# Down projection of a ConvFFN in three chunks by seven half-size products, with two weight sums made by accumulating transfers

### Which function is being tuned?

```python
up = rmsnorm(x, g_ffn) @ w_up                     # 1024 -> 2 * 2816
a, b = up[..., :D_FF], up[..., D_FF:]
a_ext = jnp.concatenate([conv_hist.astype(a.dtype), a], axis=1)
conv = conv_b + sum(a_ext[:, j:j + T] * conv_w[j] for j in range(CONV_W))
x = x + (jax.nn.silu(conv) * b) @ w_down          # 2816 -> 1024
conv_new = a_ext[:, -(CONV_W - 1):]
...
y = rmsnorm(x, g_final)
```

### Which lines change?

The down projection of the three later chunks is made by the same seven products as the up projection: 7 products of 9 matmuls (3 feature-tile pairs by 3 split terms) per output pair, where there were 8 blocks by halves, that is 72 matmuls. For that, sums of the hidden activations are formed (`hidden_mixed`, with splits of their own), and each product is added to a half row of `x_t` on its own (28 additions of 288 columns per chunk, where there were 8 of 576). A chunk's down projection opens with the first two products of two output pairs before it goes on with the first pair.

In both projections the weight sums `s1` and `s3` are no longer made by VectorE: SyncE loads one block into `landed_sum`, and GpSimd issues a transfer that adds the second block to it as it lands. The block that only these sums use is no longer loaded into the raw tile. `s2` and `s4` stay with VectorE. GpSimd's edge copies move to ScalarE. Hidden activations get a second buffer. Comment and blank lines are left out below.

```diff
+        LANDED_SUM = {"s1": 0, "s3": 1}
+        SUM_HOME = {"s2": 0, "s4": 1}
+        ADDS = [(0, 0, ALU.add), (1, 1, ALU.subtract), (0, 1, ALU.add), (0, 0, ALU.add),
+                (1, 1, ALU.subtract), (0, 1, ALU.add), (1, 0, ALU.subtract)]
+        OPENING = [(0, 0), (0, 1), (1, 0), (1, 1)]
...
-            for d in range(DOWN_PAIRS):
+            for d in range(DOWN_PAIRS if k == 0 else 0):
...
+            if k >= 1:
+                order = OPENING + [(d, q) for d in range(DOWN_PAIRS) for q in range(FACTORS) if (d, q) not in OPENING]
+                SLOTS += [("seven", k, d, q, raws + d, PRODUCTS[q][0]) for d, q in order]
+                raws += DOWN_PAIRS
...
+        def sum_source(n):
+            kind, k, i, _, _, _ = SLOTS[SUM3[n]]
+            f0, nf = CHUNKS[k]
+            w = a["w_up"][0] if kind == "up" else a["w_down"][0, f0 * P:(f0 + nf) * P, :]
+            firsts, seconds = ((f0 + i) * P, DFF + (f0 + i) * P) if kind == "up" else (2 * i * P, (2 * i + 1) * P)
+            return w.rearrange("(m l p) c -> l p m c", l=2, p=P), slice(firsts, firsts + P), slice(seconds, seconds + P)
...
 sync engine:
+            for r in range(2, raws):
+                for n in (0, 1) if r == 2 else (r - DOWN_PAIRS,) if r >= DOWN_PAIRS + 2 else ():
+                    if n >= 2:
+                        sp.wait_ge(slot_lo_ready, SUM3[n - 2] + 1)
+                    w, _, seconds = sum_source(n)
+                    for c in range(2):
+                        sp.dma_start(landed_rows(n, c), w[0, :, :, seconds]).then_inc(weight_landed[n % 2], 16)
                 raw_tile(r)
...
 gpsimd:
-            for f in range(NF):
-                wait_gate(pool, f)
-                for g in range(2):
-                    c = (TP, TE - 2)[g]
-                    ins = nc.gpsimd.tensor_copy(a_last[:, 2 * g:2 * g + 2, f], gate[:, c:c + 2])
-                ins.then_inc(edges_copied, 1)
...
+            for n in range(len(SUM3)):
+                w, firsts, seconds = sum_source(n)
+                pool.wait_ge(weight_landed[n % 2], PLAIN_LANDED + 32 * (n // 2 + 1))
+                for c, (l, which) in enumerate(((1, seconds), (0, firsts))):
+                    pool.wait_ge(sums_landed[c], SUMS_BEFORE + 16 * n)
+                    pool.dma_start(landed_rows(n, c), w[l, :, :, which], accum_op=ALU.add).then_inc(sums_landed[c], 16)
...
 vector engine:
+            def mix_hidden(f, e):
+                dve.wait_ge(hidden_ready, hidden_parts(f) + 1)
+                x, y = hidden_of(f), hidden_of(f + 1)
+                if e % 2 == 0:
+                    minus(hidden_mixed[:, 0], x[:, 0:H], x[:, H:T]).then_inc(hidden_ready, 1)
+                    return
+                link.inc(nc.vector.scalar_tensor_tensor(hidden_mixed[:, 1], hidden_mixed[:, 0], -1.0, x[:, H:T], mult, sub))
+                minus(hidden_mixed[:, 2], x[:, H:T], y[:, H:T])
+                dve.wait_ge(dve_link, link.now)
+                nc.vector.scalar_tensor_tensor(hidden_mixed[:, 3], hidden_mixed[:, 1], -1.0, x[:, 0:H], mult,
+                                               sub).then_inc(hidden_ready, 1)
...
+                elif kind == "seven":
+                    if (e, q) == (0, 0):
+                        low_hidden(f0 + nf - 1, nf - 1)
+                    dve.wait_ge(slot_used, g + 1)
+                    i, j, op = ADDS[q]
+                    x = x_t[:, 2 * e + i, j * H:j * H + H]
+                    nc.vector.tensor_tensor(x, x, seven_bank(e, PRODUCTS[q][2]), op).then_inc(down_taken, 1)
+                    if (e, q) == (0, 0):
+                        low_mixed(f0 + nf - 1, nf - 1)
                     slot_sum(g + AHEAD + 1)
...
 tensor engine:
+            def seven_product(g, d, q, tiles):
+                _, x, b = PRODUCTS[q]
+                first = q in (0, 1, 3)
+                for m in tiles:
+                    for w, y in ((slot_hi, seven_hi), (slot_hi, seven_lo), (slot_lo, seven_hi)):
+                        ins = mm(seven_bank(d, b), w[g % AHEAD][:, m * P:m * P + P], y[:, m, x],
+                                 start=(first and m == 0 and w is slot_hi and y is seven_hi),
+                                 stop=(m == 2 and w is slot_lo), skip_group_check=not first)
...
+                    if q in (2, 4, 5, 6):
+                        added(e, {2: 0, 4: 2, 5: 1, 6: 4}[q])
...
+                    if (e, q) == (0, 2):
+                        seven_product(g, e, q, range(2))
+                        pe.wait_ge(slot_lo_ready, g + 2)
+                        seven_product(g + 1, e, 3, range(2))
+                        pe.wait_ge(hidden_low, hidden_parts(f0 + nf))
+                        seven_product(g, e, q, range(2, 3))
```

More of the change, by code:

```diff
@@ L298, in build @@
         snap = [place(f"snap{c}", [P, H]) for c in range(3)]
-        hidden = place("hidden", [P, T])
-        row_sum = [place(f"row_sum{s}", [P, 4 * P]) for s in range(3)]
+        hidden = [place("hidden0", [P, T])]
+        row_sum = [place(f"row_sum{s}", [P, 4 * P]) for s in range(2)]
         tile_raw = [place("raw0", [P, KT, 2 * P])]
@@ L314, in build @@
         assert here[0] <= at["part_lo"]
+        here[0] = at["whole"]
+        hidden_mixed = place("hidden_mixed", [P, 4, H])
+        assert here[0] <= at["conv_tok"]
+        here[0] = at["part_hi"]
+        seven_hi = place("seven_hi", [P, 3, FACTORS, H], F32R)
+        assert here[0] <= at["up_lo"]
+        here[0] = at["a_hi"]
+        landed_sum = [place(f"landed_sum{c}", [P, 2, 4 * P]) for c in range(2)]
+        seven_lo = place("seven_lo", [P, 3, FACTORS, H], F32R)
+        hidden.append(place("hidden1", [P, T]))
+        assert here[0] <= at["b_hi"]
         here[0] = at["w_raw0"]
@@ L716, in build, with seven_number, adds_before, hidden_parts @@
                 raws += 1
-            for d in range(DOWN_PAIRS):
+            for d in range(DOWN_PAIRS if k == 0 else 0):
                 SLOTS += [("down", k, d, q, raws, (FIRST_DOWN_FACTORS if d == 0 else DOWN_FACTORS)[q]) for q in range(4)]
                 raws += 1
-        FIRST_OF_RAW = [next(g for g, f in enumerate(SLOTS) if f[4] == r) for r in range(raws)] + [len(SLOTS)]
+            if k >= 1:
+                order = OPENING + [(d, q) for d in range(DOWN_PAIRS) for q in range(FACTORS) if (d, q) not in OPENING]
+                SLOTS += [("seven", k, d, q, raws + d, PRODUCTS[q][0]) for d, q in order]
+                raws += DOWN_PAIRS
+        FIRST_OF_RAW = [next(g for g, f in enumerate(SLOTS) if f[4] == r) for r in range(raws)]
+        LAST_OF_RAW = [max(g for g, f in enumerate(SLOTS) if f[4] == r) for r in range(raws)]
+        SLOT_OF = {f[0:4]: g for g, f in enumerate(SLOTS)}
+        SUM3 = [g for g, f in enumerate(SLOTS) if f[5] == "s3"]
+        SUM3.sort(key=lambda g: SLOTS[g][4])
+        def seven_number(g):
+            return SLOTS[g][4] - DOWN_PAIRS
+        def adds_before(k, d):
+            return KT + FACTORS * (DOWN_PAIRS * (k - 1) + d)
+        def hidden_parts(f):
+            return min(f, PLAIN) + 2 * max(0, f - PLAIN)
+        def hidden_of(f):
+            return hidden[0] if f < PLAIN else hidden[(f - PLAIN) % 2]
         def landed_count(r):
-            return sum(32 if SLOTS[FIRST_OF_RAW[n]][0] == "up" else 16 for n in range(r % 2, r + 1, 2))
+            return sum(16 if SLOTS[FIRST_OF_RAW[n]][0] == "down" else 32 for n in range(r % 2, r + 1, 2))
         def up_pair(k, e):
@@ L728, in up_banks, with seven_bank, down_acc @@
         def up_banks(k, e):
-            return ((ps[1][:, 0], ps[1][:, 1], ps[2][:, 0]), (ps[2][:, 1], ps[3][:, 0], ps[3][:, 1]))[(k + e + 1) % 2]
+            return ((ps[1][:, 0], ps[1][:, 1], ps[2][:, 0]), (ps[2][:, 1], ps[3][:, 0], ps[3][:, 1]))[e % 2]
         def up_bank(k, e, b):
             return up_banks(k, e)[b][:, 0:H]
-        def down_acc(k, c):
-            return ps[0] if c == 0 else (ps[3], ps[1])[k % 2]
+        def seven_bank(d, b):
+            if d == 1 and b < 2:
+                return ps[0][:, b, 0:H]
+            return up_banks(1, d)[b][:, 0:H]
+        def down_acc(c):
+            return ps[3 * c]
         def block_rows(g):
@@ L742, in raw_block, with sum_rows, wait_landed_sum, landed_rows @@
             return x[:, l, i]
-        def sum_rows(name):
-            return row_sum[SUM_HOME[name]][:].rearrange("p (m c) -> p m c", c=P)
+        def sum_rows(g, name):
+            n, cols = seven_number(g), slice(0, block_rows(g) // 2 * P)
+            x = landed_sum[n % 2][:, LANDED_SUM[name], cols] if name in LANDED_SUM else row_sum[SUM_HOME[name]][:, cols]
+            return x.rearrange("p (m c) -> p m c", c=P)
+        def wait_landed_sum(engine, g, name):
+            engine.wait_ge(sums_landed[LANDED_SUM[name]], SUMS_BEFORE + 16 * (seven_number(g) + 1))
+        def sum_source(n):
[4 more added lines that the diff above has]
+            return w.rearrange("(m l p) c -> l p m c", l=2, p=P), slice(firsts, firsts + P), slice(seconds, seconds + P)
+        def landed_rows(n, c):
```

(138 more changed lines are left out.)

48 lines of the change are left out of this document (22 added, 26 removed).

### What did one profiled run look like?

How to read it: one execution, slowest core, us unless ns; L and a number is a source line. 1 busy time by engine, 2 the same in 40 slices (tenths; PEclk the granted TensorE clock), 3 DMA queues, 4 the chain that set the end, 5 groups by cost and what they waited for, 6 DMA issues and landing times.

```text
span 862.1 us, 15501 instructions
## 1 busy us (share of the span) xinstructions
PE 828.7 (96%) x5939; PEld 795.3 (92%) x5939; DVE 605.0 (70%) x1118; ACT 437.3 (51%) x793; POOL 142.8 (17%) x246
## 2 busy tenths in 40 slices
PE   5999999999999999999999999999999999999996
PEld 4798988988997899989998989999999999999995
DVE  3787766677665566554767898998469984699733
ACT  5677666646435554333334444665236652366523
POOL 5015566463000002000000100110001100011100
PEclk9999999999999999999999999999999999999999
DMA  6166434226327533120321323333233323332303
GB/s 215 49 223 169 135 94 113 81 74 233 95 73 284 204 98 122 51 73 2 97 74 50 97 74 100 97 100 110 86 89 89 90 89 95 90 98 86 115 24 111
DMA packets 105141, 91.57 MB, mean 106 GB/s; under 512 B 3008, under 2 KB 96406, under 8 KB 104819
## 3 DMA queue, kind: packets, MB, share of 16 engines
q1 hardware_dynamic: 99939, 73.51, 28.1%
q0 software_dynamic: 5136, 17.17, 6.6%
HBM read 81.32 MB, written 9.35 MB: 105 GB/s over the span
## 4 chain that ended last, share of the span: by engine, by line
PE 80%; DVE 11%; ACT 4%; issue 2%; DMA 2%; SPq 0%; DVEq 0%; ACTq 0%
PE ps L2731 23%; PE ps L434 19%; PE ps L2742 15%; PE ps L2381 4%; PE ps L2274 3%; PE ps L2561 3%; PE ps L2617 2%; PE ps L2567 1%; PE ps L2646 1%; PE ps L2667 1%; DVE w_lo L460 1%; PE ps L2361 1%; DMA x_tok<-in_x_sample 1%; DMA w_raw<-in_w_mk 1%; ACT w_hi L455 1%
## 5 line engine op out<-in xcount | busy, mean ns | idle before, releaser
L2731 PE MATMUL ps<-up_lo,slot_hi 128*128 128x288 f32 x504 | 149.2, 296 | 0.0
L2731 PE MATMUL ps<-up_hi,slot_lo 128*128 128x288 f32 x504 | 148.6, 295 | 0.0
L2731 PE MATMUL ps<-up_hi,slot_hi 128*128 128x288 f32 x504 | 148.5, 295 | 0.0
L1076 ACT ACTIVATE slot_hi<-raw 128x512 fp32r<-128x512 f32 (+2 forms) x118 | 64.6, 554 | 79.9 <-PE ps L2742 55.6
L2731 PEld LDWEIGHTS ps<-up_hi,slot_lo 128*128 128x128 f32 x504 | 95.1, 189 | 0.0
L2731 PEld LDWEIGHTS ps<-up_hi,slot_hi 128*128 128x128 f32 x504 | 95.0, 188 | 0.0
L2731 PEld LDWEIGHTS ps<-up_lo,slot_hi 128*128 128x128 f32 x504 | 94.8, 188 | 0.0
L464 DVE TENSOR_TENSOR slot_lo<-raw,slot_hi 128x512 fp32r<-128x512 f32 (+2 forms) x118 | 70.2, 598 | 31.5 <-ACT slot_hi L1076 31.0
L2742 PE MATMUL ps<-part_hi,slot_hi 128*128 128x288 f32 x352 | 75.5, 295 | 1.9 <-DVE x_t L2216 1.5
L2742 PE MATMUL ps<-part_lo,slot_hi 128*128 128x288 f32 x352 | 75.1, 295 | 0.0
L2742 PE MATMUL ps<-part_hi,slot_lo 128*128 128x288 f32 x352 | 75.0, 294 | 0.0
(11 more groups left out here) (408 smaller groups left out, 2078.5 us busy)
## 6 DMA issues: line engine op xcount, KB each, us to landing
raw<-in_w_up SPq DMA_DIRECT2D x36, 512.0 KB, 4.9
raw<-in_w_down SPq DMA_DIRECT2D x12, 768.0 KB, 4.4
w_raw<-in_w_in SPq DMA_DIRECT2D x15, 512.0 KB, 4.1
w_raw<-in_w_o SPq DMA_DIRECT2D x8, 512.0 KB, 4.0
w_raw<-in_w_mq SPq DMA_DIRECT2D x8, 512.0 KB, 4.1
w_raw<-in_w_mo SPq DMA_DIRECT2D x8, 512.0 KB, 4.0
w_raw<-in_w_up SPq DMA_DIRECT2D x8, 512.0 KB, 3.8
w_raw<-in_w_mk SPq DMA_DIRECT2D x6, 512.0 KB, 3.9
```

What stands on the lines that cost most here:

```text
L1076: return nc.scalar.activation(out, x, ACT.Copy, scale=scale)
L2731: ins = mm(up_bank(k, e, b), w[g % AHEAD][:, m * P:m * P + P], y[:, m, x], start=(first and m == 0 and w is slot_hi and y is up_hi), stop= ...
```

### What were the times without the change?

| what | value |
|---|---|
| time, median of 3 (lowest to highest) | 864.05 us (863.15 to 865.03) |
| profiled execution, time / span | 863.93 us / 862.1 us |
| TensorE busy (PE) | 828.7 us, 96% |
| VectorE busy (DVE) | 605.0 us, 70% |
| ScalarE busy (ACT) | 437.3 us, 51% |
| GpSimd busy (POOL) | 142.8 us, 17% |
| DMA queues, share of 16 engines' span | hardware 28.1%, software 6.6% |
| granted TensorE clock, mean | 0.998 |

### Did it help?

New time over old: 1.0078, so slower.

The changed kernel takes 870.75 us (median of four, 869.73 to 871.97) against 864.09 us: ratio 1.0078, 95% interval 1.0060 to 1.0095. It is slower. The page of the changed kernel: the span, busy times, and groups of instructions and of DMA issues in the columns of the page before.

What follows compares the result with a forecast made beforehand. The prediction took TensorE alone to set the pace from about 500 us. 864.05 us less 14.2 for removed matmuls plus 3 of waiting gave 852.9, predicted as 853 us, range 848 to 861.

Steps and rivals of the forecast that it cites:

- 108 matmuls fewer at 0.132 us, 14.2 us off the path: Later chunks' down projections: 63 matmuls for 72 per output pair, 108 removed at 0.132 us, 14.2 us gained on the path.
- VectorE fits, 1.16 us of work in a product of 1.19 us: Down projection: per product of 1.19 us VectorE makes a weight rest, an addition and two sevenths of a sum, 1.16 us.
- 1 us of waiting per chunk, 3 us in all: Changed down projections: VectorE close to full, hidden rests at the start, products awaiting additions; TensorE waits 3 us in all.
- Nothing in the up projection: Up projection: two sums of 0.686 us leave VectorE per feature tile, mixing and splitting add about as much; counted zero.
- Accumulating transfers free, or else the strongest risk: Weight sums: counted zero; rival: sums late, TensorE waits 1 us at each of 30 pairs, 880 us; slower overall 0.14.
- More than a pair's time: Weight sums: an accumulating transfer after a plain load has more than a pair's time to land, so zero cost.

### Why was the prediction wrong?

The prediction was 853 us (848 to 861), faster; the kernel took 870.75 us against 864.09, slower.

**The main cause.** Each of the three changed down projections opens while VectorE and ScalarE still work on the chunk's last feature tile, and that work is longer than the opening. From the last feature's gate to the addition that TensorE waits for, the in-order engines need 12.8 us in a row (709.64 to 722.40 us in the second chunk; 12.6 to 12.7 us in four variants that left the amount of work alone). In that chunk TensorE's last up matmul has already started when the gate does, and until that addition it has six down products of nine matmuls, 54 x 0.132 = 7.1 us. The rest of the 12.8 us it cannot use: it stands 4.0 us in two stops, and a lower clock between them stretches its matmuls by 1.65 us, in which it would otherwise have waited. In the kernel before, TensorE waited in none of these openings. That the amount of work is the cause was shown by cutting it: with the last feature's VectorE work on 8 columns in two chunks, every wait kept, the row took 9.1 us and the chunk fell from 106 to 103.3 us. What the change added to that row (the mixes and the rest of the mixed sums) is only a part: with that alone on 8 columns the row took 11.1 us and the kernel 867.82 us.

**The second cause** is the opening over two pairs: the second pair's raw tile and sum are needed at once, ScalarE waits for them in order (1.7 and 1.4 us in the second chunk), and the gate starts late: level with the first matmul of the down projection, and 1.2 us ahead of it (706.54 for 707.78 us) with the second pair's first two products fed from the first pair's blocks. Taken away alone in this way (868.38 us in all), this brought nothing in the second and third chunk (106.2 and 106.3 us), since the clock took it back; taken away with the other it brought another 2 us, to 101.5 and 101.2 us. Taking both away gave back 4.5 to 4.8 of the 6 us by which such a chunk is longer than it would be without a wait (106.0 against 100.1, that is 104.9 in the kernel before less 36 x 0.132).

**The clock.** Behind a TensorE stop of 2.8 us the granted clock fell to 0.5 of full (1.2 GHz of 2.4); over the next 3.70 us it was 0.54 on average, and the 16 matmuls there took 3.75 us in place of 2.1. The Trainium skill, "TensorE: Matmul & The Clock Gate", section "Part 1: The HAM clock gate", says that "the default state is throttled, and activity releases the throttle"; the trace agrees, with 0.54 over the 3.70 us behind the stop and 1.00 in the 26.6 us of steady matmuls later. Where this stretch lies between the two waits it costs nothing, and where it lies behind the last it costs about 1.5 us (28.0 against 26.5 us for the same 198 matmuls).

Point by point:

- *108 matmuls fewer at 0.132 us, 14.2 us off the path:* right. In the up projection both kernels pass 304 matmuls in 40 us, and with the waits nearly gone (last feature's work cut, second pair fed from the first pair's blocks) two chunks came within 1.1 to 1.4 us of the 100.1.
- *VectorE fits, 1.16 us of work in a product of 1.19 us:* right for the steady part (an addition took 0.451 us where I had estimated 0.45), where TensorE is busy 26.56 of 26.60 us and VectorE 24.63.
- *1 us of waiting per chunk, 3 us in all:* the step that failed. The chunks lost 7.3, 6.0 and 5.9 us, 19 us in all (319.5 us from the first matmul of the three chunks to the last, against 3 x 100.1): 11.7 us by the profile's waits for the additions, matmuls stretched by the lower clock make 1.4 to 1.7 us in each chunk, and the rest lies in smaller gaps. I had weighed VectorE's work per product, a throughput, and put the start of the down projection down as a small extra. There it is a chain, with no way to make up: hidden, mixes, their rounding on ScalarE, their rests, and all additions and weight rests queued behind, with products that wait for an addition one product back.
- *Nothing in the up projection:* right. In 40 us of it TensorE is busy 40.00 us, VectorE 36.0 where it was 38.6; the whole stage took 0.1 to 0.5 us longer than before.
- *Accumulating transfers free, or else the strongest risk:* as a risk wrong, as free nearly right. They land in 5.8 us, and without all 60 of them the kernel took 868.56 us, ratio 1.0059 (1.0041 to 1.0078) where it was 1.0078 (1.0060 to 1.0095). "More than a pair's time" failed in one place, the second pair of an opening: plain load and accumulation, one behind the other, took 8.7 us there.
- *Not seen:* the first, unchanged down projection starts 1.5 us later (507.45 for 505.96 us), behind a wait for the gate of 1.6 us that was 0.3. GpSimd's edge copies had moved to ScalarE, in the gate's chain; that they are the cause was not tried, and the start varied from 506.46 to 507.45 us over the kernels with the change.

The sum corrected: 864.1 - 14.2 + 19 + 1.5 = 870.4 us (measured: 870.75, and 869.73 in the profiled execution from which the 19 and the 1.5 are read).

Making the first two additions ahead of the last feature's product, so that the first wait would fall, made the kernel slower (874.32 us): VectorE had no gap, so the work only changed places, and the clock fell in a costlier one.

### What carries over to other kernels?

Check an engine beside the path twice: its work per step against the step in the steady part, and at each change of stage the whole row of dependent and queued work against what the bound engine can do without it. An algorithm with fewer matmuls and more combinations (mixes, rests, additions with short reach) moves work into just that row; the gain per chunk (4.7 us here) has to be larger than what the row sticks out. To find what a stall costs, cut the work of the suspect to a few columns with all waits kept, and take away two suspects together as well as one by one: alone, one of them showed nothing in these chunks.

### What did the runs show of the hardware?

- Accumulating transfers issued by GpSimd land in 5.8 us for 256 KB in rows of 512 B, and GpSimd is held 1.5 us by the issue of each. Plain loads of such blocks, issued by SyncE in the same stretch, land in 3.3 us; one plain transfer of that size by GpSimd earlier in the kernel took 3.4 us.
- The Trainium skill, "DMA: Bandwidth & Descriptors", section "Anatomy of one DMA — SWDGE (gpsimd) path", gives a fit of 2.0 us and 436 KB per us, so by estimate 2.6 us here. The trace does not agree for accumulation, and the measured 5.8 us decides.
- With a DMA share of 0.98 over 26.6 us TensorE lost nothing (26.56 of 26.60 us busy).
- Waits of up to 1.8 us left the granted clock at 1.00 in some chunks, and waits of 2.0 and 2.6 us were followed by 0.5. The length of a wait alone does not decide it: with the mixes on 8 columns, the same two waits (3.0 us, the longer one 1.7) were followed by 1.00 in one chunk and by 0.61 over 4.40 us in the next.
- Removing 1.4 us of a stall gave no time in two of the chunks, because the lower clock moved to where it counted.
